# Eight projections of a second attention layer formed by Strassen's scheme

**Trace summary.** How to read it: one execution, slowest core, us unless ns; L and a number is a source line. 1 busy time by engine, 2 the same in 40 slices (tenths; PEclk the granted TensorE clock), 3 DMA queues, 4 the chain that set the end, 5 groups by cost and what they waited for, 6 DMA issues and landing times.

```text
span 1327.3 us, 18930 instructions
## 1 busy us (share of the span) xinstructions
PE 1169.9 (88%) x7737; PEld 765.6 (58%) x7737; DVE 464.9 (35%) x1181; ACT 261.8 (20%) x664; POOL 330.9 (25%) x358
## 2 busy tenths in 40 slices
PE   7999899878656666657999999999999999999997
PEld 6855555444312222122576679997458666999843
DVE  3433722110101011010227664443762225444467
ACT  4324430100000000000335522111023222211101
POOL 6010100000000000000102349887001113987800
PEclk9999999998978887887999999999999999999999
DMA  9652658999999999999996046543541067654400
GB/s 352 208 205 103 257 225 343 414 430 424 426 429 428 428 429 428 429 425 423 390 316 192 1 129 221 191 162 125 190 169 53 1 205 238 223 161 158 158 1 32
DMA packets 101358, 335.85 MB, mean 253 GB/s; under 512 B 6728, under 2 KB 58240, under 8 KB 87069
## 3 DMA queue, kind: packets, MB, share of 16 engines
q1 hardware_dynamic: 98662, 326.33, 63.9%
q0 software_dynamic: 2416, 8.30, 1.7%
q10 hardware_dynamic: 199, 0.06, 0.0%
HBM read 333.59 MB, written 2.86 MB: 253 GB/s over the span
## 4 chain that ended last, share of the span: by engine, by line
PE 71%; DMA 18%; DVE 4%; POOL 3%; ACT 2%; issue 1%; SPq 1%; DVEq 0%; ACTq 0%; POOLq 0%
PE bank L1789 19%; PE bank L926 17%; DMA ring<-in_w_expert_up 11%; PE bank L1839 8%; PE bank L1315 5%; PE bank L1333 3%; DMA ring<-in_w_expert_down 2%; DMA ring<-in_w_expert_gate 2%; DMA wide_rows<-in_w_expert_gate 2%; PE bank L1947 2%; PE bank L1202 2%; PE bank L1760 2%; PE bank L1598 2%; PE bank L1571 1%; PE bank L1342 1%
## 5 line engine op out<-in xcount | busy, mean ns | idle before, releaser
L1789 PE MATMUL bank<-R,arena 128*128 128x128 f32 x1056 | 125.1, 275 | 0.0
L1315 PE MATMUL bank<-ring,arena 128*32 128x512 f32 x512 | 77.8, 696 | 51.1 <-DMA ring<-in_w_expert_up 39.6
L1789 PEld LDWEIGHTS bank<-R,arena 128*128 128x128 f32 x1056 | 121.5, 192 | 0.0
L3341 POOL COPY arena<-w_router 128x256 f32<-128x256 f32 x1 | 0.4, 397 | 469.0 <-PE bank L1315 469.0
L926 PE MATMUL bank<-wide_rows,ring 128*128 128x256 f32 (+1 forms) x512 | 115.9, 384 | 0.0
L2805 DVE TENSOR_TENSOR arena<-arena,bank 64x512 f32<-64x512 f32 x16 | 11.1, 691 | 296.5 <-ACT arena L2203 296.5
L1315 PE MATMUL bank<-wide_rows,arena 128*32 128x512 f32 x128 | 68.2, 685 | 50.2 <-DMA arena<-in_w_expert_up 38.5
L926 PEld LDWEIGHTS bank<-wide_rows,ring 128*128 128x128 f32 x512 | 96.1, 190 | 16.2 <-issue 2.1
L1789 PE MATMUL bank<-wide_rows,ring 128*128 128x128 f32 x704 | 91.2, 275 | 1.5 <-ACT wide_rows L2188 1.5
L1789 PEld LDWEIGHTS bank<-wide_rows,ring 128*128 128x128 f32 x704 | 84.7, 192 | 2.5 <-ACT wide_rows L2188 2.5
L1839 PE MATMUL bank<-arena 128*128 128x512 f32 x176 | 81.4, 593 | 0.5 <-DVE arena L3188 0.5
(11 more groups left out here) (429 smaller groups left out, 1940.3 us busy)
## 6 DMA issues: line engine op xcount, KB each, us to landing
ring<-in_w_expert_down SPq DMA_DIRECT2D x29, 2048.0 KB, 16.4
ring<-in_ffn_w_in SPq DMA_DIRECT2D x44, 1024.0 KB, 8.3
ring<-in_w_expert_gate SPq DMA_DIRECT2D x16, 2048.0 KB, 25.7
ring<-in_w_expert_up SPq DMA_DIRECT2D x16, 2048.0 KB, 33.4
arena<-in_w_expert_up SPq DMA_DIRECT2D x14, 2048.0 KB, 32.5
ring<-in_ffn_w_out SPq DMA_DIRECT2D x10, 2048.0 KB, 7.7
ring<-in_w_in SPq DMA_DIRECT2D x7, 2048.0 KB, 15.7
arena<-in_w_expert_gate SPq DMA_DIRECT2D x7, 2048.0 KB, 26.9
```

What stands on the lines that cost most here:

```text
L1315: last = pe.matmul(bank[e % 2][at:at + SLOTS, :], xg_tile(e % 2, k)[:, SLOTS * r:SLOTS * r + SLOTS], w[r][:, kk, :], start=k == 0, stop=k ...
L1789: last = pe.matmul(up_banks[layer][u % 4][i][:, at * P:(at + 1) * P], weights(k), columns(k), start=k == 0, stop=k == KT // 2 - 1)
```

**Old kernel.**

| what | before |
|---|---|
| time, median of 3 runs | 1334.54 us (1327.78 to 1336.5) |
| the profiled execution: its time / its span | 1329.38 us / 1327.3 us |
| busy: TensorE (PE) / VectorE (DVE) / ScalarE (ACT) / GpSimd (POOL) | 88% / 35% / 20% / 25% |
| mean granted TensorE clock | 0.95 of full |
| attention 2, from its first projection to its last product | about 985 to 1113 us |

**Computes.**

```python
def moba_shared_kv(x, w_kv):                      # w_kv: 1024 x 1536
    k, v = jnp.split(x @ w_kv, 2, axis=-1)        # k, v: 256 x 768 each
    ...
q, qm = split_cols(x @ b_w_in[i], B_IN_SIZES)     # q: 256 x 768, qm: 256 x 256
o_main = moba_attention(heads(q), k_mean, k_blk, v_blk, rel_bias)
o_mem = memory_attention(qm.reshape(B, S, MEM_HEADS, MEM_HEAD_DIM), mem, w_mem_kv)
mix = jnp.concatenate([o_main, o_mem], axis=-1) @ w_out
x = layer_norm(ALPHA * x + mix, ln1_g[layer], ln1_b[layer])
ffn = conv_ffn(x, ffn_w_in[layer], ffn_conv_w[layer], ffn_conv_b[layer], ffn_w_out[layer])
```

**Change tried.** Eight projection jobs (`b_q` 0 to 2, `b_k` 1 and 2, `b_v` 0 to 2) are formed over halves of rows, features and columns: seven products of 128 x 512 by 512 x 128 in place of eight. `b_v` now has three jobs of 256 columns over both row blocks where it had four. Each such job takes two PSUM banks (`..._sums` and the rows). GpSimd forms four sums of the weights' quarters for each job, two jobs ahead; VectorE forms four sums of `XT` once, and after each job puts the products together in `halves_summed`; ScalarE then copies the bank out as before. The sums lie in a ring place that is kept free for them and in free parts of the arena. The order of the loads of FFN 2 changes with it.

```diff
+HALVED = [("b_q", 0), ("b_v", 0), ("b_k", 1), ("b_q", 1), ("b_k", 2), ("b_q", 2), ("b_v", 1), ("b_v", 2)]
+HALVED_BEHIND = (0, 1, 2, 4, 6, 8, 9, 11)
...
     ffn(0)
-    order += [("b_in", 1), ("kv", 0), ("b_in", 0), ("kv", 1), ("kv", 2)] + [("b_out", c) for c in range(2)]
-    ffn(1)
+    order += [("b_in", 1), ("kv", 0), ("b_in", 0), ("kv", 1), ("kv", 2), ("free", 7)]
+    order += [("ffn_in1", 1)] + [("b_out", c) for c in range(2)]
+    ffn(1, but=1)
...
-    return [("b_qm", 0), ("b_k", 0), ("step", 0), ("b_q", 0), ("step", 1), ("b_v", 0), ("step", 2), ("b_v", 1), ("step", 3), ("step", 4),
-            ("b_k", 1), ("step", 5), ("step", 6), ("b_q", 1), ("step", 7), ("step", 8), ("b_v", 2), ("step", 9), ("b_v", 3), ("step", 10),
-            ("b_k", 2), ("step", 11), ("b_q", 2), ("step", 12), ("step", 13), ("begun", 0), ("step", 14), ("begun", 1), ("step", 15),
-            ("begun", 2), ("step", 16), ("begun", 3), ("step", 17), ("step", 18), ("step", 19)]
+    order = [("b_qm", 0), ("b_k", 0)]
+    for i in range(20):
+        order.append(("step", i))
+        if i in HALVED_BEHIND:
+            order.append(HALVED[HALVED_BEHIND.index(i)])
+        if 13 <= i < 17:
+            order.append(("begun", i - 13))
+    return order
...
+        if (what, i) in HALVED:
+            j.add_part(what + "_sums", i, "V")
         if what[:2] == "b_":
             j.add_part(what, i, "A")
...
+        sums_slot = ring[:, w_free % RING, :].rearrange("p (s n) -> p s n", n=QUARTER)
+        turned_sums = [sums_slot[:, i, :].rearrange("p (k t) -> p k t", t=P) for i in range(4)]
+        column_sums = [[v.rearrange("p (k n) -> p k n", n=P) for v in home] for home in (
+            [sums_slot[:, 4 + i, :] for i in range(4)],
+            [view(at_free + i * 4 * P, 4 * P) for i in range(3)] + [view(at_tail + 2 * 4 * P, 4 * P)])]
+        half_results = view(at_tail + 3 * 4 * P, 4 * P)
...
+        def halved_columns(what, i):
+            at = 768 + 2 * i * P if what == "b_v" else 2 * i * P
+            w = wide_unit("b_in" if what == "b_q" else "kv", at // HALF)
+            return [[w[:, KT // 2 * j:KT // 2 * (j + 1), at % HALF + c * P:at % HALF + (c + 1) * P] for j in range(2)] for c in range(2)]
...
-            for c, job in ((0, ("b_k", 1)), (1, ("b_k", 2)), (2, ("b_v", 3))):
+            for c, job in ((0, ("b_k", 1)), (1, ("b_k", 2)), (2, ("b_v", 2))):
...
             def project(what, i):
-                if what == "b_v":
-                    tb, at, n = i % 2, (768, 1024)[i // 2], (256, 512)[i // 2]
-                    c = at // HALF
-                    wk[c] = wait_weights(pe, ("kv", c)).rearrange("p (k n) -> p k n", n=HALF)
-                    b = to_fill(pe, "b_v", i)
-                    product(b[:, 0:n], [(XT[:, k, tb * P:(tb + 1) * P], kv_cols(at, n)(k)) for k in range(KT)]).then_inc(job_done, 1)
-                    return
-                at = 768 if what == "b_qm" else 2 * i * P
-                key = ("kv" if what == "b_k" else "b_in", at // HALF)
-                (wk if what == "b_k" else wq)[at // HALF] = wait_weights(pe, key).rearrange("p (k n) -> p k n", n=HALF)
-                tiles(what, i, [(kv_cols(at + r * P, P) if what == "b_k" else b_cols(at + r * P)) for r in range(2)])
+                j = HALVED.index((what, i))
+                (a_low, a_high), (_, b_high) = halved_columns(what, i)
+                w, x = column_sums[j % 2], turned_sums
+                now = lambda k, tb: XT[:, KT // 2 * k:KT // 2 * (k + 1), tb * P:(tb + 1) * P]
+                wait_weights(pe, unit_of(what, i))
+                sums, rows = to_fill(pe, what + "_sums", i), to_fill(pe, what, i)
+                def part(b, at, columns, turned):
+                    for k in range(KT // 2):
+                        left, right = (turned, columns) if what == "b_v" else (columns, turned)
+                        last = pe.matmul(b[:, at * P:(at + 1) * P], left[:, k, :], right[:, k, :], start=k == 0, stop=k == KT // 2 - 1)
+                    return last
+                part(sums, 0, a_low, now(0, 0))
+                part(rows, 0, a_high, now(1, 0))
+                pe.wait_ge(second_sums["x_sums"], 4)
+                part(rows, 2, b_high, x[3])
+                pe.wait_ge(second_sums["w_sums"], 4 * j + 4)
+                part(sums, 2, w[0], x[0])
+                part(sums, 3, w[1], x[1])
+                part(sums, 1, w[2], x[2]).then_inc(job_done, 1)
+                part(rows, 1, w[3], now(1, 1)).then_inc(job_done, 1)
...
                 elif what == "b_v":
-                    at, n = (0, 256)[i // 2], (256, 512)[i // 2]
-                    empty("b_v", i, (vrow[:, i % 2, at:at + n], lambda b, n=n: b[:, 0:n], ACT.Copy))
+                    wait_emptied(act, "b_v_sums", i)
+                    empty("b_v", i, (vrow[:, :, i * T:(i + 1) * T].rearrange("p t (c n) -> p t c n", n=P),
+                                     lambda b: b[:, :].rearrange("p (c t n) -> p t c n", c=2, n=P), ACT.Copy))
                 elif what in ("b_k", "b_q"):
+                    if (what, i) in HALVED:
+                        wait_emptied(act, what + "_sums", i)
                     empty(what, i, ((kT if what == "b_k" else qT)[:, 2 * i:2 * i + 2, :], pair, ACT.Copy))
...
+            def halves_summed(what, i):
+                x = filled(dve, what + "_sums", i)
+                y, r = filled(dve, what, i), half_results
+                twos = lambda v: v.rearrange("p (a b) -> p a b", b=P)
+                step(dve.tensor_copy(r[:, 0:P], x[:, 0:P]))
+                step(tt(r[:, P:2 * P], r[:, 0:P], x[:, P:2 * P], ALU.add))
+                tt(twos(r[:, 2 * P:4 * P]), twos(x[:, 2 * P:4 * P]), r[:, P:2 * P].unsqueeze(1).broadcast_to([P, 2, P]), ALU.add)
+                step(tt(y[:, 0:P], r[:, 0:P], y[:, 0:P], ALU.add))
+                tt(y[:, 3 * P:4 * P], r[:, 3 * P:4 * P], x[:, 2 * P:3 * P], ALU.add)
+                count_emptied(tt(y[:, P:3 * P], r[:, 2 * P:4 * P], y[:, P:3 * P], ALU.add))
...
-            layer_norm(1, add_y("ffn0"), ln_cols("xTb", 0, 2), halves=((0, 1), (1, 0)))
+            layer_norm(1, add_y("ffn0"), ln_cols("xTb", 0, 2), columns_summed(1, "xTb", turned_sums, 0), halves=((0, 1), (1, 0)))
             attention_step, n_sets = attend(1)
             for i in range(n_sets + LATE + 2):
                 attention_step(i)
+                if i - 1 in HALVED_BEHIND:
+                    halves_summed(*HALVED[HALVED_BEHIND.index(i - 1)])
...
+                    behind = u - len([key for key in att if key[0] == 0])
+                    if layer and behind in HALVED_BEHIND[:-2]:
+                        columns_added(HALVED_BEHIND.index(behind) + 2)
+            def columns_added(j):
+                what, i = HALVED[j]
+                (a_low, a_high), (b_low, b_high) = halved_columns(what, i)
+                s, made, before = column_sums[j % 2], second_sums["w_sums"], 4 * j
+                wait_weights(pool, unit_of(what, i))
+                if j >= 2:
+                    pool.wait_ge(job_done, jobs.number(*HALVED[j - 2]) + 1)
+                pool.tensor_tensor(s[0], b_low, b_high, ALU.add).then_inc(made, 1)
+                pool.tensor_tensor(s[1], a_low, b_low, ALU.subtract).then_inc(made, 1)
+                pool.wait_ge(made, before + 1)
+                pool.tensor_tensor(s[2], s[0], a_low, ALU.subtract).then_inc(made, 1)
+                pool.wait_ge(made, before + 3)
+                pool.tensor_tensor(s[3], a_high, s[2], ALU.subtract).then_inc(made, 1)
...
+            pool.wait_ge(phase_sems["ffn0"]["first"], 7)
+            columns_added(0)
+            wait_emptied(pool, "xTb", 2)
+            columns_added(1)
```

More of the change, by code:

```diff
@@ L114, in ring_units, with ffn @@
     order += [("a_out", 0), ("free", 1), ("free", 2), ("a_out", 1), ("free", 4)]
-    def ffn(layer):
+    def ffn(layer, but=None):
         first[f"ffn{layer}"] = len(order)
-        order.extend([(f"ffn_in{layer}", j) for j in range(STEPS_F)] + [(f"ffn_out{layer}", j) for j in range((STEPS_F + 1) // 2)])
+        order.extend([(f"ffn_in{layer}", j) for j in range(STEPS_F) if j != but] + [(f"ffn_out{layer}", j) for j in range((STEPS_F + 1) // 2)])
     start = len(order)
     ffn(0)
-    order += [("b_in", 1), ("kv", 0), ("b_in", 0), ("kv", 1), ("kv", 2)] + [("b_out", c) for c in range(2)]
-    ffn(1)
+    order += [("b_in", 1), ("kv", 0), ("b_in", 0), ("kv", 1), ("kv", 2), ("free", 7)]
+    order += [("ffn_in1", 1)] + [("b_out", c) for c in range(2)]
+    ffn(1, but=1)
     late = order[start:]
@@ L129, in ring_units @@
         placed.pop()
-    first["late"] = late
+    first["late"] = [key for key in late if key != ("ffn_in1", 1)]
+    first["late"].insert(first["late"].index(("ffn_in1", 0)) + 1, ("ffn_in1", 1))
     return order[:start] + placed, first
@@ L293, in build @@
     att = attention_units()
+    w_free = units.index(("free", 7))
+    x_sums_before, w_sums_before = (0, 4), (0, 4 * len(HALVED))
     with ExitStack() as ctx:
@@ L440, in build @@
```

(56 more changed lines are left out.)

**Outcome.** Change in run time: +1.9%.

The changed kernel takes 1357.22 us (median of 4 runs, 1354.23 to 1361.11) against 1331.98 us for the kernel before (4 runs). The ratio is 1.0193, with a 95% interval of 1.0167 to 1.0218: 1.9% slower. The runs of one kernel spread over some 7 to 9 us, so a profiled execution can lie some us off the median.

The account below looks back on a forecast made before the run. TensorE was taken as the bound, busy 73.34 of 75.00 us. Saving 6.3 us of products, less 1 to 2 us for late sums or banks, gave about 5 us less: 1329 us, 1321 to 1337 in 8 of 10.

Parts of the forecast that it names:

- The saving of TensorE: Attention 2's projections: about 56.3 us of products removed, eight jobs of 6.25 us (50.0 us) added, so 6.3 us saved.
- the extra work of VectorE: Beside TensorE's products in attention 2: six operations a job, about 2 us a job, 17 us more, which fits.
- two jobs' sums: GpSimd's sums before attention 2: two jobs' share of 41 us falls before 1001 us; the remaining about 31 us fits.
- the 1 to 2 us set aside for late sums: Allowance in attention 2 for sums or banks that come late: 1 to 2 us taken off the saving.
- three steps behind, so most delays are absorbed: Attention 2's softmax lies three steps behind, so most delays are absorbed; 1 to 2 us taken off for late sums or banks.
- The rival that the prediction named: ScalarE waits for VectorE's putting together, holding TensorE 3 us at each of eight jobs: 1352 us; slower by over 1%, 0.05.

**Why the prediction was wrong.**

The forecast was 1329 us, no change within 1%; it came to 1357.22 us.

**The saving of TensorE was nearly right.** It was put at 6.3 us, from 0.112 us a record. At the full clock a new job takes 6.36 to 6.45 us up to the next step, while an old one took 7.10 (1001.61 to 1008.71 us in the profile of before); over all jobs the saving is some 5 us. The size of the extra work of VectorE (17 us forecast, 16.6 measured) and GpSimd (41 us for 32 sums, 39.6 measured at 1.27 us each) was right too. The forecast had two jobs' sums made before the first halved job needs them; in the trace of the changed kernel GpSimd began them 0.95 us ahead of that job (1005.20 against 1006.15 us) and TensorE waited 1.23 us, within the 1 to 2 us set aside for late sums. The Trainium skill, "GPSIMD Engine Reference", section 1, Specifications, says that GpSimd shares its SBUF interfaces with VectorE and contends with those VectorE instructions that have two SBUF inputs or run in a 2-port mode. VectorE's 128x128 sum here reads one input from PSUM, and it took 287 ns beside GpSimd's work, as in FFN 2 of the kernel before.

**The step that failed is "three steps behind, so most delays are absorbed".** It meant that the softmax work of the attention steps runs three steps ahead of its use, so that a late result on VectorE or ScalarE, both of which had most of their time free, would not reach TensorE. That looked at how much work an engine has and how deep the softmax is, not at the order in which ScalarE takes its work. The main cause of the 1.9% is the place of one copy in ScalarE's order. The copy of a finished projection now has to wait until VectorE has put the halves together, which VectorE does behind its part of the next attention step. The copy of the turned softmax weights is queued behind it, and TensorE needs that copy at once when two steps follow each other without a projection: their one PSUM bank gives a slack of one step, not of three. TensorE stood still for 20.5 us at five places, the longest for 4.75 us. With the eight copies moved behind the next step's work and nothing else changed, the kernel took 1335.43 us, attention 2 took 129.70 us in place of 155.87, and the five idle times were gone. With only the copies held back in the kernel before, whose products were whole, until VectorE had made some copies that stand in for the sums, it took 1349.94 us against 1330.52, with three such idle times where three such pairs of steps are.

**A term was missing: the clock.** After an idle time of about 4 us TensorE's granted clock was 0.50, the lower of its two levels, for the next 3 to 7 us of work. Filling the idle times with products of zeros kept it at 1.00 and shortened attention 2 from 155.87 to 143.34 us (the kernel took 1343.96 us), so the fall cost 12.5 us, over half as much again as the standing still. The Trainium skill, "TensorE: Matmul & The Clock Gate", Part 1, says that an idle TensorE falls to half rate; by that rule each stop costs more than its length, and the trace agrees with 0.50 behind the stops.

The sum from the traces: 5 us of products saved, 20.5 us of idle time at five places, 1.2 us for GpSimd's late first sums, 1.5 us of short waits of the kernel before gone, and 12.5 us of lower clock: -5 + 20.5 + 1.2 - 1.5 + 12.5 = 27.7 us, beside the 27.5 measured in attention 2.

**The rival that the prediction named was the right one, and its chance was set too low.** It said that ScalarE waits in order for VectorE and holds TensorE for 3 us at each of eight jobs, giving 1352 us; slower by over 1% had a chance of 0.05. It happened at five of eight, where no projection fills the time, and each cost some 4.1 us of idle time and 2.5 us of clock. Its 24 us of idle time came near the 20.5 measured only because too many places were taken at too short a wait.

Two things stay open. The kernel with ScalarE's copies moved is still 4.9 us above the kernel before, of which its trace shows 1.35 in attention 2, where two waits for VectorE's copy of an output (2.36 us each) eat the saving. The rest lies, as far as the traces show, in the stretch ahead, whose end moved between 985.1 and 992.2 us in the traces of the six kernels, all of it ahead of the first product of FFN 1 (777.6 to 784.6 us). The changed kernel with products of zeros has there the same program as the changed one and yet began attention 2 at 985.12 us, as the kernel before did at 985.20, so the later start does not always come with the change; whether it comes more often with it was not settled. Nor was it tried whether the saving can be had with all the waits removed.

**What to carry to other kernels.**

When a change puts a new producer (here VectorE's sums) ahead of a copy, look at what stands behind that copy in the same engine's order, and who waits for it: free time did not help ScalarE here, which stood idle for 5.94 us ahead of the late copy while the input of the copy behind it was ready. Depth of a pipeline counts only for the resource that is that deep; here eight buffers of softmax rows stood beside one bank for turning them. A stop of TensorE of some microseconds should be priced with the slow work behind it (20.5 us of idle time brought 12.5 us more here), and where a stop cannot be avoided, products of zeros in a free bank can buy that part back, as they did here.

**What the runs showed of the hardware.**

The granted clock fell after idle times shorter than the 4 us ones, but not after each: with ScalarE's copies moved behind its next step, two idle times of 2.36 and 2.35 us ended 11.9 us apart (at 1044.81 and 1056.72), and the work behind the first ran at 1.00 and behind the second at 0.64, as these windows show (the idle times lie within the first and second of them):

```profile
1041.90:1047.30 5.40, 3.04 (x31) 2.65 (x30) 3.55 (x13) 3.06 (x10) 4.64 (x5) 1.00 0.96 366
1047.30:1056.70 9.40, 7.06 (x64) 6.04 (x63) 3.69 (x13) 1.90 (x6) 4.13 (x5) 1.00 0.39 124
1056.70:1061.50 4.80, 4.78 (x29) 4.63 (x29) 0.76 (x4) 1.55 (x6) 4.35 (x4) 0.64 0.61 194
```

With VectorE putting the halves together ahead of its step, the clock also fell soon after an idle time of 1.65 us (ended at 1045.44): the work to 1047.00 ran at 1.00 and the next 2 us at 0.51, while behind the idle times of 2.24 us (ended at 1034.05) and 1.66 us (ended at 1058.25) it stayed at 1.00. So in these traces the length of one idle time does not by itself say whether the clock falls.

```profile
1045.40:1047.00 1.60, 1.56 (x16) 1.14 (x16) 0.96 (x5) 1.41 (x5) 1.29 (x2) 1.00 1.05 408
1047.00:1049.00 2.00, 2.00 (x11) 1.99 (x10) 0.57 (x3) 1.04 (x5) 2.00 (x3) 0.51 1.05 396
```
